# Expert down weights by column quarters, with the last batches' down steps moved to the end of the layer

### What does this kernel compute?

```python
h = x
for layer in range(DEPTH):
    hn = rms_norm(h, norm_mix_g[layer])
    if layer % 2 == 0:
        h = h + hybrid_lru_mlstm_mixer(hn, ...)
    else:
        h = h + diff_attention(hn, diff_w_qkv[j], diff_w_o[j], ...)
    h = h + hierarchical_moe(rms_norm(h, norm_ffn_g[layer]), ..., moe_w_up[layer], moe_w_down[layer])
return rms_norm(h, final_norm_g)

def hierarchical_moe(...):        # gates: (256, 32), two nonzero in a row
    for e in range(N_EXPERTS):
        h = t @ w_up[e]                                        # (256, 1024) @ (1024, 1024)
        h = jax.nn.silu(h[:, :EXPERT_FF]) * h[:, EXPERT_FF:]
        y = y + gates[:, e:e + 1] * (h @ w_down[e])            # (256, 512) @ (512, 1024)
```

### What does the change do?

The down weights are stored by quarters of 256 columns, so that a down step is one quarter of the output columns for the whole hidden width, and each quarter is added back when it is done. In layer 0 the down steps of the last five batches, in layer 1 those of the last batch, are put behind all up steps, quarter by quarter: all deferred batches' first quarter, then their second, and so on. When a quarter of the columns has received all batches, it is copied to `h`, and in layer 0 it is transposed and multiplied with the matching rows of the first three chunks of the next mixer (a `part`) between the down steps of the following quarters. These three chunks are loaded between the down steps of the second quarter, so that their slots are held until the end of the stage. The parts are summed on DVE, and the row norm is applied to the finished sums. In layer 1 the final norm's squares and its gain are applied by quarters. The check on `dense` stands ahead of the first deferred batch. The first gather of each expert stage is split around the first up step.

```diff
+QUARTER = D // 4
+NQ = D // QUARTER
+DEFER = (5, 1)
+EARLY = 3
...
+def down_step(layer, b, q):
+    first = NB - DEFER[layer]
+    base = layer * LAYER_STEPS + MIX_STEPS
+    if b < first:
+        return base + b * MOE_STEPS + KT + q
+    return base + first * MOE_STEPS + DEFER[layer] * KT + q * DEFER[layer] + b - first
+def load_order():
+    for layer in range(LAYERS):
+        first = NB - DEFER[layer]
+        for n in range(EARLY * layer, MIX_STEPS):
+            yield layer * LAYER_STEPS + n
+        for b in range(first):
+            for n in range(KT):
+                yield up_step(layer, b, n)
+            for q in range(NQ):
+                yield down_step(layer, b, q)
+        for b in range(first, NB):
+            for n in range(KT):
+                yield up_step(layer, b, n)
+        for q in range(NQ):
+            for b in range(first, NB):
+                if layer == 0 and q == 1 and b - first < EARLY:
+                    yield LAYER_STEPS + b - first
+                yield down_step(layer, b, q)
...
+def late_order(layer):
+    last = DEFER[layer]
+    groups = EARLY if layer == 0 else 0
+    waiting, credit, n = [], 0.0, 0
+    for q in range(NQ):
+        for j in range(last):
+            yield ("down", q, j)
+            if n > 0:
+                yield ("scatter", n - 1)
+            n += 1
+            if q > 0 and j == 0:
+                yield ("rows", q - 1)
+            if groups and q > 0:
+                credit += 2 * groups / last
+                if j == 1:
+                    yield ("turn", q - 1)
+                    waiting += [("part", q - 1, c, i) for c in range(groups) for i in range(2)]
+                    continue
+                while credit >= 1 and waiting and (q, j) != (NQ - 1, last - 1):
+                    credit -= 1
+                    yield waiting.pop(0)
+    if waiting:
+        yield waiting.pop(0)
+    yield ("scatter", n - 1)
+    yield ("rows", NQ - 1)
+    yield from waiting
+    if groups:
+        yield ("turn", NQ - 1)
+        yield ("norm",)
+        end = [("part", NQ - 1, c, i) for c in range(groups) for i in range(2)]
+        rooted = [("root", c, i) for c in range(groups) for i in range(2)]
+        yield end[0]
+        yield ("spread",)
+        yield end[1]
+        todo = [rooted[0], rooted[1], ("scale", 0), rooted[2], ("scale", 1), rooted[3]] + rooted[4:]
+        for n, x in enumerate(end[2:]):
+            yield from todo[2 * n:2 * n + 2]
+            yield x
+        yield from todo[2 * len(end[2:]):]
...
+        def acc_of(t, q):
+            return acc[t * 2 + q % 2][:, q // 2 * QUARTER:(q // 2 + 1) * QUARTER]
+        def hT_of(layer, b):
+            return late_hT[b - first_late[layer]] if b >= first_late[layer] else hT
...
+        def part_of_chunk(c, i):
+            n = 2 * (c // 3)
+            if c % 3 == 2:
+                return dv[:, i, c // 3 * HALF:(c // 3 + 1) * HALF]
+            return (dq, dk)[c % 3][:, 2 * (n + i):2 * (n + i) + 2, :].rearrange("p a s -> p (a s)")
...
+            for step in load_order():
+                layer = step // LAYER_STEPS
+                if step == up_step(layer, first_late[layer], 0):
+                    dense(layer)
+                load(step)
+                if step == 1:
+                    small_parameters()
...
+            def down(layer, b, q):
+                no, step = down_no(layer, b, q), down_step(layer, b, q)
+                y, turned = hy[no % 2], hT_of(layer, b)
+                w = slot(step).rearrange("p (e f n) -> p e f n", e=EB, f=FT)
+                wait_slot(pe, step)
+                for f in range(FT):
+                    for e in range(EB):
+                        ins = pe.matmul(y[e * CAP:(e + 1) * CAP, 0:QUARTER], turned[:, f, e * CAP:(e + 1) * CAP],
+                                        w[:, e, f, :], start=(f == 0), stop=(f == FT - 1), skip_group_check=True)
+                ins.then_inc(steps_done, 1)
+            def scatter(layer, b, q):
+                no = down_no(layer, b, q)
+                pe.wait_ge(y_copied, no + 1)
+                if b == first_late[layer] and q >= 2:
+                    if layer == 0:
+                        pe.wait_ge(h_ready, TT * NH + TT * (q - 1))
+                    else:
+                        pe.wait_ge(xs_filled, TT * (q - 1))
+                for t in range(TT):
+                    pe.matmul(acc_of(t, q), sgt_of(layer, b)[:, t, :], y_s[:, no % 2, :],
+                              start=False, stop=False, skip_group_check=True).then_inc(scattered, 1)
...
+                if late:
+                    return
                 pe.wait_ge(hT_ready, b + 1)
-                for n in range(FT):
-                    j = KT + n
-                    wait_slot(pe, base + j)
-                    for half in range(NH):
-                        for e in range(EB):
-                            ins = pe.matmul(hy[half][e * CAP:(e + 1) * CAP, :], hT[:, n, e * CAP:(e + 1) * CAP],
-                                            slot_e(base + j)[:, e, half * HALF:(half + 1) * HALF],
-                                            start=(n == 0), stop=(n == FT - 1), skip_group_check=True)
-                        if n == FT - 1 and half == 0:
-                            ins.then_inc(y_half, 1)
-                    ins.then_inc(steps_done, 1)
-                pe.wait_ge(y_act, b + 1)
-                for t in range(TT):
-                    for half in range(NH):
-                        if t == 0 and half == 1:
-                            pe.wait_ge(y_dve, b + 1)
-                        pe.matmul(acc[t * NH + half][:, :], sgt[:, t, :], y_s[:, half * HALF:(half + 1) * HALF],
-                                  start=False, stop=False, skip_group_check=True).then_inc(scattered, 1)
+                for q in range(NQ):
+                    down(layer, batch, q)
+                    if q > 0:
+                        scatter(layer, batch, q - 1)
+                scatter(layer, batch, NQ - 1)
+            def late_part(x):
+                _, g, c, i = x
+                late_wait_read(pe, ("turn", g))
+                late_wait_free(pe, x)
+                wait_slot(pe, LAYER_STEPS + c)
+                w, bank, ks = slot_k(LAYER_STEPS + c), late_bank(x), (2 * g, 2 * g + 1)
+                if c % 3 == 2:
+                    for k in ks:
+                        ins = pe.matmul(bank[:, :], raw[:, k, i * P:(i + 1) * P], w[:, k, :],
+                                        start=(k == ks[0]), stop=(k == ks[1]))
+                else:
+                    for a in range(2):
+                        for k in ks:
+                            n = (2 * i + a) * P
+                            ins = pe.matmul(bank[:, a * S:(a + 1) * S], w[:, k, n:n + P], raw[:, k, :],
+                                            start=(k == ks[0]), stop=(k == ks[1]))
+                late_fulled(ins, x)
+            def late_downs(layer):
+                first = first_late[layer]
+                order = [(b, q) for q in range(NQ) for b in range(first, NB)]
+                pe.wait_ge(hT_ready, (layer + 1) * NB)
+                for x in late_order(layer):
+                    if x[0] == "down":
+                        down(layer, first + x[2], x[1])
+                    elif x[0] == "scatter":
+                        scatter(layer, *order[x[1]])
+                    elif x[0] == "turn":
+                        q = x[1]
+                        late_wait_free(pe, x)
+                        for t in range(TT):
+                            pe.wait_ge(h_ready, TT * NH + TT * q + t + 1)
+                            for a in range(2):
+                                k = 2 * q + a
+                                ins = pe.transpose(late_bank(x)[:, a * S + t * P:a * S + (t + 1) * P],
+                                                   h[:, t, k * P:(k + 1) * P], ident[:, :])
+                        late_fulled(ins, x)
+                    elif x[0] == "part":
+                        late_part(x)
+                    elif x[0] == "spread":
+                        spread_root(1)
...
-            feature_major(2)
             s1 = LAYER_STEPS
-            project_raw(1, 0, "dq0")
-            spread_root(1)
-            project_raw(1, 1, "dq1")
-            pe.wait_ge(xT_ready, 2)
-            project_T(s1 + 1, ["dk0", "dk1"])
-            project_N(s1 + 2, ["dv0", "dv1"])
...
+            def copy_y(layer, b, q):
+                no = down_no(layer, b, q)
+                act.wait_ge(steps_done, down_step(layer, b, q) + 1)
+                if no >= 2:
+                    act.wait_ge(scattered, TT * (no - 1))
+                act.activation(y_s[:, no % 2, :], hy[no % 2][:, 0:QUARTER], ACT.Copy).then_inc(y_copied, 1)
...
+            def late_downs(layer):
+                order = late_order(layer)
+                if layer == 0:
+                    act.wait_ge(lsum_ready, 1)
+                    act.activation(lsum, lsum, ACT.Exp).then_inc(lsum_exp, 1)
```

(154 more changed lines are left out.)

296 lines of the change are left out of this document (167 added, 129 removed).

### What does the profiler show before the change?

One profiled execution on the slowest core, in us unless ns is written; L12 is line 12 of the kernel. 1 busy time (PEld: TensorE's weight loads), 2 busy tenths in 40 slices (PEclk: granted clock), 3 DMA queues, 4 the chain that ended last, 5 costly groups with the idle time before them and its releaser, 6 DMA issues.

```text
span 1181.1 us, 11376 instructions
## 1 busy us (share of the span) xinstructions
PE 877.9 (74%) x5044; PEld 393.9 (33%) x5044; DVE 207.7 (18%) x460; ACT 108.4 (9%) x261; POOL 15.6 (1%) x35
## 2 busy tenths in 40 slices
PE   7999999766575767665799988896666566666665
PEld 5867443212121212121286744432212121212111
DVE  3744231101010101010213343301000101000102
ACT  1312110000000000000202331000000000000001
POOL 1000000000000000000000000000000000000000
PEclk9999999889887778897899988998897988887968
DMA  9953589999999999999995317899999999999995
GB/s 363 429 231 130 237 333 429 427 428 427 429 428 427 429 428 427 427 429 426 427 427 215 140 72 276 330 428 428 428 427 428 428 428 427 429 427 427 428 429 218
DMA packets 32981, 441.48 MB, mean 374 GB/s; under 512 B 5024, under 2 KB 5152, under 8 KB 6176
## 3 DMA queue, kind: packets, MB, share of 16 engines
q1 hardware_dynamic: 32624, 440.13, 88.9%
q10 hardware_dynamic: 304, 0.56, 0.1%
HBM read 439.63 MB, written 1.05 MB: 373 GB/s over the span
## 4 chain that ended last, share of the span: by engine, by line
DMA 55%; PE 40%; DVE 3%; issue 1%; ACT 1%; POOL 0%; SPq 0%; POOLq 0%; DVEq 0%
DMA ring<-in_moe_slots 54%; PE bank L663 8%; PE bank L807 7%; PE bank L837 4%; PE bank L674 4%; PE bank L758 3%; PE bank L791 3%; PE bank L615 3%; PE bank L986 2%; PE bank L848 1%; PE bank L942 1%; PE bank L637 1%; DMA ring<-in_mixer_slots 1%; PE bank L960 1%; PE bank L829 0%
## 5 line engine op out<-in xcount | busy, mean ns | idle before, releaser
L807 PE MATMUL bank<-ring,arena 128*32 128x512 f32 x2016 | 295.2, 720 | 166.8 <-DMA ring<-in_moe_slots 166.8
L837 PE MATMUL bank<-ring,arena 128*32 128x512 f32 x960 | 139.6, 723 | 67.4 <-DMA ring<-in_moe_slots 57.7
L807 PEld LDWEIGHTS bank<-ring,arena 128*32 128x32 f32 x2016 | 60.9, 120 | 365.2 <-DMA ring<-in_moe_slots 235.4
L663 PE MATMUL bank<-hx,ring 128*128 128x256 f32 x448 | 98.9, 380 | 0.1
L663 PEld LDWEIGHTS bank<-hx,ring 128*128 128x128 f32 x448 | 84.4, 190 | 12.0 <-issue 0.9
L837 PEld LDWEIGHTS bank<-ring,arena 128*32 128x32 f32 x960 | 30.5, 124 | 163.1 <-DMA ring<-in_moe_slots 90.8
L1591 DVE TENSOR_TENSOR arena<-bank,cols 128x512 f32<-128x512 f32 x32 | 22.1, 691 | 345.8 <-PE bank L791 345.8
L791 PEld LDWEIGHTS bank<-arena,xs 128*128 128x128 f32 x512 | 63.5, 203 | 34.0 <-issue 33.6
L791 PE MATMUL bank<-arena,xs 128*128 128x128 f32 x512 | 68.8, 291 | 2.1 <-DVE arena L1605 1.2
L848 PE MATMUL bank<-arena 128*128 128x512 f32 x128 | 61.8, 626 | 0.0
L1143 ACT ACTIVATE arena<-bank 128x512 f32<-128x512 f32 x16 | 9.6, 597 | 563.6 <-PE bank L807 563.6
(11 more groups left out here) (233 smaller groups left out, 474.7 us busy)
## 6 DMA issues: line engine op xcount, KB each, us to landing
ring<-in_moe_slots SPq DMA_DIRECT2D x186, 2048.0 KB, 40.7
ring<-in_mixer_slots SPq DMA_DIRECT2D x15, 2048.0 KB, 39.8
arena<-in_moe_slots SPq DMA_DIRECT2D x4, 2048.0 KB, 9.9
hx<-in_moe_slots SPq DMA_DIRECT2D x2, 2048.0 KB, 7.7
ring<-in_mixer_slots SPq DMA_DIRECT2D x2, 1024.0 KB, 8.4
xs<-in_x_turned SPq DMA_DIRECT2D x2, 512.0 KB, 4.1
hx<-in_x SPq DMA_DIRECT2D x2, 512.0 KB, 7.7
out<-xs SPq DMA_DIRECT2D x2, 512.0 KB, 2.6
```

The lines of the kernel that those rows point to most:

```text
L663: ins = pe.matmul(bank_of(name)[:, c * S:(c + 1) * S], w[:, k, n:n + P], xT[:, k, :], start=(k == 0), stop=(k == KT - 1))
L807: ins = pe.matmul(hy[half][e * CAP:(e + 1) * CAP, :], xg[buf][:, n, e * CAP:(e + 1) * CAP], slot_e(base + n)[:, e, half * HALF:(half + 1) ...
L837: ins = pe.matmul(hy[half][e * CAP:(e + 1) * CAP, :], hT[:, n, e * CAP:(e + 1) * CAP], slot_e(base + j)[:, e, half * HALF:(half + 1) * HAL ...
```

### What were the times without the change?

| quantity | value |
|---|---|
| time, median of 3 | 1180.94 us (1180.49 to 1183.19) |
| profiled execution: its time, its span | 1182.84 us, 1181.1 us |
| busy: PE (matmul), DVE, ACT, POOL | 877.9, 207.7, 108.4, 15.6 us |
| moved by DMA | 441.48 MB, mean 374 GB/s |
| share of the chain that ended last | DMA 55%, PE 40%, DVE 3% |

### What was expected?

It took the expert stages as bound by the weight stream and the second mixer by PE. Its terms were 1181 - 17 (layer 0) + 1 (lag) - 4.5 (tail) - 0.5 (split gather) = 1160 us, range 1150 to 1170.

### Did it help?

Change in run time: -0.91%.

| quantity | before | after |
|---|---|---|
| time, median of 4 | 1180.82 us (1180.49 to 1183.19) | 1170.41 us (1169.06 to 1172.21) |
| ratio, 95% interval | | 0.9909 (0.9889 to 0.9928), 8.5 to 13.1 us less |
| profiled execution: its time, its span | 1182.84, 1181.1 us | 1169.06, 1167.3 us |
| moved by DMA | 441.48 MB | 441.63 MB |
| last down step of layer 0 starts | 578.45 us | 601.17 us |

The change is faster by 0.9%, about half of what was forecast. The two profiled executions lie 13.8 us apart, the medians 10.4: the trace of before is 2.0 us slower than the median of its runs, that of after 1.35 us faster. So single stages can be compared, but their sum is some 3 us too large.

The account below looks back on a forecast made before the run.

Parts of the forecast that it names:

- the tail: From the last landing to the span's end, 15.4 us before: cheaper adding back and earlier copies, squares and gains win 4.5 us.
- where the time is won: Bytes do not change; time is won only where the second mixer's full-ring stretch gets shorter, and in the tail.
- the work behind the last down step: Layer 0, before the attention: only the last quarter of three chunks, 10.5 of 42 us, stays; 31.5 us lie in PE's idle time.
- the price of the loads: Three chunk loads ahead of layer 0's last down step make it come 14.7 us later, steps landing 4.9 us apart.
- the lag of 1 us: Deferred stage of layer 0: 1 us of the gain subtracted for lag, as the stage fits narrowly.
- The cost of a step: Deferred stage: down step 1.92 us, adding back a quarter 1.0, 1.2 parts of 1.75; together 5.0 us per 4.9 us step.
- 15 steps for the parts: Deferred stage: 15 steps with parts, costing 10 instead of 4.9 us each were PE at half clock.
- the slack of the first quarter: Deferred stage: the first of the four quarters and the three loads leave slack.
- PE not keeping up: Deferred stage, strongest way to slower: PE at half clock costs 76 us more, about 1236 us; chance of slower 0.04.
- The split first gather: First gather of each expert stage, split around the first up step: gives 0.5 us.

### Why was the prediction half right?

It said 1160 us, 21 us less than before, and 10.4 us were measured. **The main cause of the smaller gain is that the deferred stage became bound by the matrix engine: the last down step of layer 0 started 6.4 us after its weights had landed, where the forecast allowed 1 us.** With half of the work of the early parts taken out and every load left as it was, that down step started where its weights landed (594.77 instead of 601.17 us), and the kernel took 1161.0 instead of 1170.4 us; 1.7 us of that are two halved parts behind the step. Of the 10.4 us by which the forecast was too low, the lag makes 5.4, later landings in layer 0 1.6 and the tail 0.5; about 3 lie between the traces and the medians and stay open.

**What was right: where the time is won.** The expert stages are bound by the weight stream, the second mixer by PE, and the bytes do not change; the gain came as shorter DMA idle time between 600 and 800 us (share 0.72 instead of 0.66) and as a shorter tail. With all parts and the three chunk loads put behind the last down step the kernel took 1182.3 us, no less than before (ratio 1.0004, interval 0.9991 to 1.0017), and its attention's first projection started 2.1 us later than before. So the gain in layer 0 needs the multiplication between the down steps. In that kernel PE also waited 3.5 us for the chunks behind the step; no run moved the parts alone.

**What came out near, in part by luck: the work behind the last down step.** The forecast had the attention about 20.7 us (52.2 - 31.5) after that step, with one quarter's six parts (10.5 us) in between; it was 20.2 us (601.17 to 621.39). But eight parts stood there, 8 x 1.73 = 13.8 us, because two of the third quarter were left over. The rest of the stretch, adding back, transposes and waits, took 6.4 us where the forecast had carried over 10.2 (52.2 - 42) from before. The two misses nearly cancel; the left-over parts were no term of the forecast.

**What was right: the price of the loads.** The three chunk loads were to put the landing of the last down step 14.7 us later, at 593.2; it landed at about 594.8 (535.97 + 12 x 4.9). Of the 1.6 us more, 1.1 are there from the start of the kernel, ahead of all expert work: the first product starts 0.26 us later and takes 9.85 instead of 9.01 us, and at the routing of layer 0 the kernel is 1.1 us behind (153.81 against 152.71). In four other kernels with the deferred stage the first product took 9.40 to 9.89 us. What slows it was not tested.

**What was wrong: the lag of 1 us.** The cost of a step was sized nearly rightly. Down step, adding back and 1.2 parts were put at 5.0 us per landing of 4.9 us; in the trace a whole quarter of five steps takes 25.4 us (563.01 to 588.41), 5.1 a step, against 24.5. The mistake was to count 15 steps for the parts and to take the slack of the first quarter as available. A part needs the finished and transposed quarter of `h`, and this order lets it start only behind the third down step of the second quarter. By then PE had idled for 18.1 us (8.35 + 5.18 + 4.56), because the three chunk loads lie between those down steps, and only 12 landings were left, 12 x 4.9 = 58.8 us. Into them had to go, with the trace's durations:

| work from 535.97 to the last down step | us |
|---|---|
| 12 down steps at 1.86, and 1.0 more at the half clock | 23.3 |
| 12 times adding back at 1.06, and 0.7 more at the half clock | 13.4 |
| 16 parts at 1.73 | 27.7 |
| transposes of two quarters | 1.0 |
| sum (measured: 601.17 - 535.97 = 65.2) | 65.4 |

65.2 - 58.8 = 6.4 us is the lag. The forecast had named PE not keeping up as the greatest danger, but by a half clock through the whole stage, at 76 us. The granted clock was 0.93 from 536 to 560 us and 1.00 behind, and the lower level makes only 1.7 us of the lag; the rest is 16 parts in 12 steps where 1.2 a step were counted, and 5.1 us a step. Two changes of this balance confirm it. With six deferred batches the parts could begin three landings (14.7 us) sooner and PE had three down steps more to do (3 x 2.92 = 8.8 us), which should give 5.9 us: 1164.4 us were measured, 6.0 less, of which the trace shows 4.8 at the first projection between the heads. With two parts moved into the idle time ahead of the third down step the kernel took 1166.4 us, 4.0 less, of which the trace shows 2.0. So the direction is confirmed twice, the size only within 1 to 2 us.

**The shape of the stage cost little.** In the kernel with six deferred batches PE had caught up, and three parts in a row then put the last down step 2.7 us behind its landing. The narrow products cost nothing in themselves: 32 records of 256 columns take 1.93 us, 16 of 512 columns took 1.92 us. With them weights for 32 columns are loaded twice as often, 32 loads instead of 16 in a down step; the loads take 1.45 us and lie within the 1.93 us of the products. The Trainium skill, in "TensorE: Matmul & The Clock Gate", section "Step-by-step: what each phase is for", says that the engine loads the next weights while the current product runs; this trace agrees, with these 1.45 us inside 1.93.

**The tail** was to give 4.5 us. From the start of the last down step to the end of the span it was 15.4 us and is 11.4: 4.0 us. The forecast drew most of it from adding back, 3.1 us. That gave 2.1, as two quarters stand behind the last down step (1.99 us against 4.14 for the whole). Another 1.2 us come from the last down step itself, 1.93 instead of 3.14 us, which no term of the forecast held: before, it ran in part at the lower clock (granted 0.83 from 1160 to 1170 us). What stands behind adding back, with most squares and gains done before, is 0.7 us shorter.

**The split first gather** was to give 0.5 us. In both layers the first up step starts 2.9 and 2.8 us after the gather begins instead of 3.8 and 3.7, 0.9 us sooner. No run had it alone, so what it is worth in the time is not shown.

**What stays open.** The terms as the traces have them (9.3 us at the start of the attention, of which 8.4 are left at the first projection between its heads, 1.4 us more up to the last landing of layer 1, 4.0 us in the tail) come to 8.4 + 1.4 + 4.0 = 13.8 us, and the medians differ by 10.4. The trace of before was taken in a run 2.0 us above its median and that of after in one 1.35 us below. What varies between runs was not isolated. One candidate is the clock within the attention: from the first projection between the heads to the first transposes of the finished rows the same work took 95.5 us before (632.40 to 727.93) and 92.9 after (623.96 to 716.87), with a granted clock of 0.83 and 0.91 from 680 to 720 us. That is 2.6 us in favour of the trace of after which the change does not explain.

### What carries over to other kernels?

Before you fill an engine's idle time with work from behind, ask from which moment that work can start, and add up both sides from there to the deadline; idle time that lies before the last input is ready does not count, however much of it there is. Work that is moved under a transfer bound stays free only as long as the engine keeps up with the landings: here 65.2 us of work met 58.8 us of landings. The waits in the timeline show at once which side leads: as soon as the down steps no longer waited for DMA, the engine had become the bound.

### What did the runs show of the hardware?

After the waits of 8.35, 5.18 and 4.56 us the down steps took 3.55, 3.64 and 2.90 us instead of 1.93; the granted clock in 510 to 536 us was 0.74 on average, and 1.00 from 560 on, when PE had no idle time. The lower of the two levels, 1.2 GHz, thus added 1.7 us (1.0 in the third down step, 0.7 in the adding back behind it) to the start of the stretch that was short of time; in the first two it fell into idle time. The Trainium skill, in "TensorE: Matmul & The Clock Gate", section "What's actually happening", has it that the throttled state is the default and that activity lifts it; the trace agrees, with 0.74 where PE was busy for 9.87 of 26 us and 1.00 where it was busy throughout.

Executions of one kernel differ by up to 4.5 us (1178.64 to 1183.16 us over 13 runs of before), and here a pair of traces overstated a gain of 10.4 us by a third (13.8).
